# Output projection, layer norm and MLP of the first block in one stage, the MLP taking the residual before it is normalised

## The edit

out_stage, the norm between and mlp_stage become out_mlp_stage. As each feature tile of the residual is finished, it is multiplied by the norm's gain and the modulation (one column per tile and stream), split, and used as the MLP's operand; nothing is centred or scaled first. Two columns per stream (gain and bias) are appended to that operand, so each product with w1 also gives the product of w1 with them: layer 0 multiplies 512 and 260 columns instead of 512 and 256, layer 1 256 and 258 instead of 512. Each result is then evicted by VectorE as (product minus mean times the gain column), times the reciprocal deviation; ScalarE adds the bias column in its relu and squares that for the high part, while VectorE squares it too. The sums for mean and variance are matmuls within the first product (`between`), the variance being that of the residual less a shift, the mean of its first feature tile. VectorE and ScalarE normalise x itself for the residual within the first quarter. That quarter is peeled from the loops of VectorE and ScalarE, and TensorE's loops are written out. The scratch of the convolution moves to a tensor of its own.

```diff
...
-    out = gemm(core, f)[0:m, :]
+    out = bank(core, 2 * f, 1024)[0:m, :]
+    cuts = cuts or [(a, b, a) for a, b in parts(width)]
...
-        for a, b in parts(width):
-            pe.matmul(out[:, a:b], w_high[:, k, 0:m], high(k, a, b), start=(first and k == 0), stop=False, skip_group_check=True)
-            pe.matmul(out[:, a:b], w_high[:, k, 0:m], low(k, a, b), start=False, stop=False, skip_group_check=True)
-
+        for a, b, at in cuts:
+            to = out[:, at:at + b - a]
+            pe.matmul(to, w_high[:, k, 0:m], high(k, a, b), start=(first and k == 0), stop=False, skip_group_check=True)
+            pe.matmul(to, w_high[:, k, 0:m], low(k, a, b), start=False, stop=False, skip_group_check=True)
+
+    if between is not None:
+        between()
...
-        for a, b in parts(width):
-            mm = pe.matmul(out[:, a:b], w_low[:, k, 0:m], high(k, a, b), start=False, stop=(last and k == kts - 1),
+        for a, b, at in cuts:
+            mm = pe.matmul(out[:, at:at + b - a], w_low[:, k, 0:m], high(k, a, b), start=False, stop=(last and k == kts - 1),
                            skip_group_check=True)
...
+def out_mlp_stage(core, l):
...
     nc, both = core.nc, l == 0
     w = T if both else TX
+    merged, split, u = view(core, 0, KT), core.hidden, core.u
...
+    tile = lambda n: core.arena[:, n * T:(n + 1) * T]
+    pre, tmp, squares = (tile(n) for n in range(3))
+    total, square_total, shift, mean, rstd, half = core.total, *(tile(n) for n in range(9, 14))
+    y = [tile(14), tile(15)]
+    var = y[0]
+    gain, bias, res_bias = (core.seam[:, 16 * n:16 * n + 8 * ns].rearrange("p (k j) -> p k j", j=ns) for n in range(3))
+    res_gain, cols = core.seam[:, 48:56], core.seam[:, 56:60]
+    if both:
+        cuts = [(0, 512, 0), (512, T + 4, 512)]
+        pieces = [(a, b, lambda t, a=a, b=b: t[:, a:b]) for a, b in spans]
+        result = [lambda f, a=a, b=b: gemm(core, f)[:, a:b] for a, b in spans]
+    else:
+        cuts = [(0, 256, 0), (256, TX + 2, 512)]
+        two = lambda t: t[:, 0:TX].rearrange("p (g e) -> p g e", e=256)
+        pieces = [(0, TX, two)]
+        result = [lambda f: bank(core, 2 * f, 1024).rearrange("p (g e) -> p g e", e=512)[:, :, 0:256]]
+    extra = lambda f: bank(core, 2 * f, 1024)[:, T:T + 2 * ns]
+    use = lambda i, q: 4 + 8 * i + q // 2
+    evictions = lambda k: free[k % 2].at(k // 2 + 2)
+    def made(k):
+        return [] if k < 2 else [0, 1] if k == 2 else [k - 1]
...
         @block.tensor
         def _(pe):
             high, low = split.operands()
+            for g in range(KT):
+                product(core, pe, run_out, g // 4, g % 4, g // 2, g % 2, high, low, width=w,
+                        ready=lambda k: pe.wait_ge(s["merged_split"].sem, s["merged_split"].at(k + 1)))
+                if g == 1:
+                    pe.wait_ge(free[0].sem, evictions(0))
+                    for a, b in parts(w):
+                        mm = pe.matmul(gemm(core, 3)[:, a:b], core.ones, core.x[:, 0, a:b], start=True, stop=True)
+                    mm.then_inc(s["shift_summed"].sem, 1)
+            def sums():
+                step = core.flag("total_step")
+                pe.wait_ge(step.sem, step.at(KT))
+                for a, b in parts(w):
+                    mm = pe.matmul(gemm(core, 2)[:, a:b], core.ones, total[:, a:b], start=True, stop=True)
+                mm.then_inc(s["summed"].sem, 1)
+                pe.wait_ge(s["shift_ready"].sem, s["shift_ready"].at(1))
+                pe.wait_ge(s["square_step"].sem, s["square_step"].at(KT))
+                for a, b in parts(w):
+                    mm = pe.matmul(gemm(core, 3)[:, a:b], core.ones, square_total[:, a:b], start=True, stop=True)
+                mm.then_inc(s["square_summed"].sem, 1)
+            high, low = u.operands()
+            pe.wait_ge(s["gains_split"].sem, s["gains_split"].at(2))
+            for i in range(quarters):
+                for q in range(KT):
+                    product(core, pe, run, i, q, use(i, q), q % 2, high, low, cuts=cuts, between=sums if i == q == 0 else None,
+                            ready=lambda k: pe.wait_ge(s["u_split"].sem, s["u_split"].at(k + 1)))
+                for q in range(KT):
+                    product(core, pe, run, i, KT + q, use(i, KT + q), q % 2, lambda k, a, b: hidden_high[:, k, a:b],
+                            lambda k, a, b: hidden_low[:, k, a:b], width=w,
+                            ready=lambda k: pe.wait_ge(s["hidden_ready"].sem, s["hidden_ready"].at(8 * i + k + 1)))
         @block.scalar
         def _(act):
+            first_high_parts(core, act, run_out)
             for k in range(KT):
+                act.activation(split.high[:, k, 0:w], merged[:, k, 0:w], ACT.Copy).then_inc(s["merged_high"].sem, 1)
             scale_residual(core, act, l, 2, f"b_out{l}", spans)
+            act.wait_ge(s["gain_step"].sem, s["gain_step"].at(3))
+            for n, source in enumerate((gain, bias)):
+                act.activation(u.high[:, :, w + n * ns:w + (n + 1) * ns], source, ACT.Copy).then_inc(s["gain_step"].sem, 1)
+            for k in range(KT):
+                g = k + LEAD
+                if g < KT:
+                    high_part(core, act, run_out, g // 4, g % 4)
+                else:
+                    high_part(core, act, run, 0, g - KT)
+                act.wait_ge(free[k % 2].sem, evictions(k))
+                for j, (a, b) in enumerate(spans):
+                    ins = act.activation(u.high[:, k, a:b], core.x[:, k, a:b], ACT.Copy, scale=gain[:, k, j:j + 1])
+                ins.then_inc(s["u_high"].sem, 1)
+                if k == 1:
+                    act.wait_ge(s["shift_summed"].sem, s["shift_summed"].at(1))
+                    act.activation(shift[:, 0:w], gemm(core, 3, w), ACT.Copy, scale=1.0 / P).then_inc(s["shift_ready"].sem, 1)
+                for t in made(k):
+                    act.wait_ge(s["y_made"].sem, s["y_made"].at(t + 1))
+                    act.activation(y[t % 2][:, 0:w], y[t % 2][:, 0:w], ACT.Square).then_inc(s["squared"].sem, 1)
+            act.wait_ge(s["y_made"].sem, s["y_made"].at(KT))
+            act.activation(y[1][:, 0:w], y[1][:, 0:w], ACT.Square).then_inc(s["squared"].sem, 1)
+            act.activation(core.eps[:, 3:4], core.eps[:, 0:1], ACT.Ln)
+            act.wait_ge(s["var_step"].sem, s["var_step"].at(1))
+            act.activation(mean[:, 0:w], gemm(core, 2, w), ACT.Copy, scale=1.0 / D).then_inc(s["mean_ready"].sem, 1)
+            act.wait_ge(s["var_step"].sem, s["var_step"].at(3))
+            act.activation(rstd[:, 0:w], var[:, 0:w], ACT.Ln, bias=core.eps[:, 0:1]).then_inc(s["logged"].sem, 1)
+            act.wait_ge(s["logged"].sem, s["logged"].at(1))
+            act.activation(rstd[:, 0:w], rstd[:, 0:w], ACT.Exp, scale=-0.5).then_inc(s["rstd_step"].sem, 1)
+            act.activation(core.eps[:, 3:4], core.eps[:, 0:1], ACT.Relu)
+            for i, last in bodies(act, quarters, 1):
+                for q in range(KT):
+                    ahead(core, act, run, i, q, last)
+                    act.wait_ge(s["evicted"].sem, s["evicted"].at(q + 1) + 8 * i)
+                    for j, (a, b, _) in enumerate(pieces):
+                        ins = act.activation(tmp[:, a:b], pre[:, a:b], ACT.Relu, bias=cols[:, ns + j:ns + j + 1])
+                    ins.then_inc(s["relu_ready"].sem, 1)
+                    act.wait_ge(s["relu_ready"].sem, s["relu_ready"].at(q + 1) + 8 * i)
+                    act.activation(hidden_high[:, q, 0:w], tmp[:, 0:w], ACT.Square).then_inc(s["high_made"].sem, 1)
+                    if isinstance(i, int) and i == 0:
+                        act.wait_ge(s["normalised"].sem, s["normalised"].at(q + 1))
+                        for j, (a, b) in enumerate(spans):
+                            ins = act.activation(core.x[:, q, a:b], core.x[:, q, a:b], ACT.Identity, scale=res_gain[:, q:q + 1],
+                                                 bias=res_bias[:, q, j:j + 1])
+                        ins.then_inc(scaled.sem, 1)
+                for q in range(KT):
+                    ahead(core, act, run, i, KT + q, last)
         @block.vector
         def _(dve):
...
             for k in range(KT):
+                dve.wait_ge(s["merged_high"].sem, s["merged_high"].at(k + 1))
+                nc.vector.tensor_tensor(split.low[:, k, 0:w], merged[:, k, 0:w], split.high[:, k, 0:w].bitcast(F32),
+                                        ALU.subtract).then_inc(s["merged_split"].sem, 1)
+            step = s["gain_step"]
+            norm_gain, norm_bias = (col(core, f"ln1_{n}{l}", 0, KT).unsqueeze(2).to_broadcast([P, KT, ns]) for n in "gb")
+            mod = core.mod[l]
+            nc.vector.tensor_tensor(gain, mod[:, 32:40, 0:ns], norm_gain, ALU.mult).then_inc(step.sem, 1)
+            nc.vector.tensor_tensor(bias, mod[:, 32:40, 0:ns], norm_bias, ALU.mult).then_inc(step.sem, 1)
+            dve.wait_ge(step.sem, step.at(2))
```

(123 more changed lines are left out.)

157 lines of the change are left out of this document (55 added, 102 removed).

## What the kernel has to compute

```python
def sq_relu_mlp(u, w1, b1, w2, b2):
    return jnp.square(jax.nn.relu(u @ w1 + b1)) @ w2 + b2
...
    for l in range(DEPTH):
        with_ctx = l < DEPTH - 1
...
        x = layer_norm(alpha * x + g1 * y, ln1_g[l], ln1_b[l])
        x = layer_norm(alpha * x + g2 * sq_relu_mlp(x * (1.0 + sc2) + sh2, w1[l], b1[l], w2[l], b2[l]), ln2_g[l], ln2_b[l])
        if with_ctx:
            ctx = layer_norm(alpha * ctx + cg1 * yc, ln1_g[l], ln1_b[l])
            ctx = layer_norm(alpha * ctx + cg2 * sq_relu_mlp(ctx * (1.0 + csc2) + csh2, w1[l], b1[l], w2[l], b2[l]),
                             ln2_g[l], ln2_b[l])
```

## Where the time went without the edit

| | before |
|---|---|
| time, median of 3 | 3681.63 us (3680.53 to 3684.66) |
| profiled execution | 3686.76 us, span 3684.9 us |
| TensorE matmul busy | 3365.5 us, 91% of the span |
| VectorE, ScalarE, GpSimd busy | 1766.0, 1163.7, 1153.4 us |
| 1104 to 1142 us (layer 0, norm and modulation) | TensorE busy 15.04 of 38 us, granted clock 0.74 |
| 1142 to 1166 us (first product of the MLP) | TensorE busy 17.94 of 24 us, granted clock 0.62 |
| 1166 to 1650 us (the MLP of layer 0) | TensorE busy 468.06 of 484 us, VectorE 132.60, clock 0.99 |
| 2550 to 2582 us (layer 1, norm and modulation) | TensorE busy 14.31 of 32 us, granted clock 0.70 |
| 2582 to 2602 us (first products of the MLP) | TensorE busy 15.57 of 20 us, granted clock 0.71 |
| 2602 to 2920 us (most of the MLP of layer 1) | TensorE busy 308.53 of 318 us, VectorE 113.69, clock 0.98 |

### Profiler output for the unedited kernel

The page is one execution under the profiler, slowest core; times in us unless marked ns, Lnnn a source line. Parts: engine busy times, 40 slices in busy tenths (PEclk is TensorE's granted clock), DMA queues, the critical chain, the costliest instruction groups (busy, mean ns, idle before and its releaser), DMA issues. The chain is left out here.

```text
span 3684.9 us, 49267 instructions
## 1 busy us (share of the span) xinstructions
PE 3365.5 (91%) x18380; PEld 2683.7 (73%) x18380; DVE 1766.0 (48%) x2347; ACT 1163.7 (32%) x1722; POOL 1153.4 (31%) x573
## 2 busy tenths in 40 slices
PE   4999999799996999997799997997999979799998
PEld 3888577688875888886577566885777757588786
DVE  3769444612335231233787555124433367677525
ACT  1233333522225121222242334324322255323223
POOL 3423001432322222222442013442444424244442
PEclk8999999899997999999899997998999999899998
DMA  5222253022211212211222340332233321133232
GB/s 165 63 56 55 52 161 109 7 63 64 62 57 29 63 58 60 62 58 46 64 73 55 98 121 7 96 92 63 79 91 91 89 71 52 57 92 97 83 94 75
DMA packets 549122, 270.01 MB, mean 73 GB/s; under 512 B 55922, under 2 KB 547146, under 8 KB 548827
## 3 DMA queue, kind: packets, MB, share of 16 engines
q1 hardware_dynamic: 547330, 267.20, 25.6%
q10 hardware_dynamic: 889, 0.30, 0.0%
q0 software_dynamic: 736, 0.17, 0.0%
HBM read 265.50 MB, written 2.10 MB: 73 GB/s over the span
## 5 line engine op out<-in xcount | busy, mean ns | idle before, releaser
L374 POOL TENSOR_TENSOR weights_low<-weight_ring,weights_high 128x1024 fp32r<-128x1024 f32 (+1 forms) x408 | 979.4, 2402 | 1703.6 <-ACT weights_high L365 1662.9
L365 ACT ACTIVATE weights_high<-weight_ring 128x1024 fp32r<-128x1024 f32 (+1 forms) x408 | 410.5, 1009 | 1616.3 <-PE ps L455 1548.0
L449 PE MATMUL ps<-u_high,weights_high 128*128 128x512 f32 (+1 forms) x1440 | 535.8, 382 | 58.6 <-DVE u_low L756 42.4
L450 PE MATMUL ps<-u_low,weights_high 128*128 128x512 f32 (+1 forms) x1440 | 523.9, 374 | 0.0
L449 PEld LDWEIGHTS ps<-u_high,weights_high 128*128 128x128 f32 x1440 | 277.1, 192 | 125.8 <-issue 36.5
L449 PE MATMUL ps<-mlp_u_high,weights_high 128*128 128x512 f32 (+1 forms) x768 | 272.9, 368 | 53.5 <-DVE mlp_u_low L756 41.7
L455 PE MATMUL ps<-u_high,weights_low 128*128 128x512 f32 (+1 forms) x1440 | 318.9, 369 | 1.9 <-POOL weights_low L374 1.9
L450 PEld LDWEIGHTS ps<-u_low,weights_high 128*128 128x128 f32 x1440 | 277.7, 193 | 51.3 <-issue 3.5
L1106 DVE SCALAR_TENSOR_TENSOR arena<-arena,vectors 128x512 f32<-128x512 f32 x360 | 292.7, 864 | 31.9 <-DVE arena L1106 28.8
L455 PEld LDWEIGHTS ps<-u_high,weights_low 128*128 128x128 f32 x1440 | 248.9, 190 | 48.1 <-POOL weights_low L374 2.4
L449 PE MATMUL ps<-hidden_high,weights_high 128*128 128x512 f32 (+1 forms) x768 | 263.7, 357 | 15.4 <-DVE hidden_low L2323 15.4
(11 more groups left out here) (494 smaller groups left out, 5636.8 us busy)
## 6 DMA issues: line engine op xcount, KB each, us to landing
weight_ring<-in_w_in SPq DMA_DIRECT2D x262, 256.0 KB, 3.2
weight_ring<-in_w SPq DMA_DIRECT2D x256, 256.0 KB, 3.1
weight_ring<-in_w_mod SPq DMA_DIRECT2D x192, 256.0 KB, 3.9
weight_ring<-in_w_up SPq DMA_DIRECT2D x88, 256.0 KB, 3.1
weight_ring<-in_w_out SPq DMA_DIRECT2D x48, 256.0 KB, 3.1
weight_ring<-in_w_down SPq DMA_DIRECT2D x32, 256.0 KB, 3.1
weight_ring<-in_w_mla_out SPq DMA_DIRECT2D x32, 128.0 KB, 2.3
weight_ring<-in_w_conv_out SPq DMA_DIRECT2D x32, 128.0 KB, 2.3
```

Source lines behind the costliest of these rows:

```text
L365: act.activation(core.ring_high[:, split_slot(run, q), 0:n], core.ring[:, slot, 0:n], ACT.Copy).then_inc(core.high_ready.sem, 1)
L374: core.nc.gpsimd.tensor_tensor(core.ring_low[:, split_slot(run, q), 0:n], core.ring[:, (run.first + q) % SLOTS, 0:n], high.bitcast(F32), A ...
L449: pe.matmul(out[:, a:b], w_high[:, k, 0:m], high(k, a, b), start=(first and k == 0), stop=False, skip_group_check=True)
L450: pe.matmul(out[:, a:b], w_high[:, k, 0:m], low(k, a, b), start=False, stop=False, skip_group_check=True)
```

## Forecast, written ahead of the run

The prediction took TensorE to bound both layers; 90 us of seam less 13 left, 8 overload, 16 at weight changes and 8 for columns and narrower matmuls gave 45 us net, so 3637 us, range 3612 to 3662.

## On the chip

Faster: a run takes 1.4% less time than it did.

| | before | after |
|---|---|---|
| time, median | 3681.81 us (4 runs, 3680.53 to 3684.66) | 3631.33 us (4 runs, 3621.41 to 3635.21) |
| ratio | | 0.9858, 95% interval 0.9837 to 0.9878 |
| span of the profiled execution | 3684.9 us | 3633.4 us |
| TensorE, VectorE busy | 3365.5, 1766.0 us | 3357.7, 1948.2 us |

A forecast was written before the change was run, and what follows sets the result against it.

The forecast's parts named there:

- 90 us of seam: Between output projection and MLP: idle TensorE time, fallen clock included, 51 us in layer 0 and 39 in layer 1.
- 13 us of it left: At both seams: shift and sum matmuls, the last feature tile's wait and the chain to the first eviction remain, 13 us.
- 24 us for VectorE's overload and longer stalls: In the MLP: new VectorE work costs 8 us for overload and 16 us at changes from w1 to w2.
- 8 us for wider and narrower matmuls: In the MLP's products: the appended columns and layer 1's narrower matmuls cost 8 us.
- The wait for the last feature tile: At each seam: some five VectorE operations against 5 us of products that hide them, about 2 us a layer.
- 8 us for overload: Products with w1: VectorE needs 7.7 of 8.4 us in layer 0, about 6.3 of 5.5 in layer 1's first quarter.
- 16 for the eight changes of weights: At each of eight changes from w1 to w2 TensorE waits 2 us more, 16 us.
- TensorE stands nearly still only at the seam: Layer 0's MLP: TensorE is busy 468 of 484 us and nearly still only where norm and modulation lie between products.

## Review

### Why the prediction was right in its total, and where its steps were not

The prediction was 3637 us, in a range of 3612 to 3662; the kernel took 3631. It summed 90 us of seam, 13 us of it left, 24 us for VectorE's overload and longer stalls, and 8 us for wider and narrower matmuls, 45 us net. Measured were 50 us between the medians, at a ratio of 0.9858 (0.9837 to 0.9878).

**Main cause, right.** The kernel is faster because TensorE no longer stands between the output projection and the MLP while the norm is finished. By the traces the two seams fell from 51.4 and 39.0 us to 7.5 and 7.6, 75 us together. With the two sums moved ahead of the MLP's first product and TensorE made to wait for the finished deviation, and all else as in the changed kernel, they were 23.1 and 18.7 and the kernel was 0.4% slower (0.9901 of the kernel before). So 27 of the 75 us come from running products while sums and deviation are made, and the other 49, by difference, from work taken out of the chain: centring before the squares, the sum of the squares by 32 matmuls in layer 0 and 16 in layer 1 (12.45 and 9.50 us of TensorE), scaling, the affine pass and the modulation. No run separates these.

**What of the seam stays, somewhat low.** 13 us were forecast. Measured were 15.1 at the seams, 2.2 for the extra matmul that gives the shift and 1.7 of waits in the third products, 19 us. The wait for the last feature tile was put at 2 us a layer and was 3.2 and 4.1, where VectorE's passes in that chain were held by GpSimd (3.16 us for a sum of 0.96 in layer 0, 3.43 for two centring passes of 0.69 in layer 1), which the forecast had charged only within the MLP.

**Longer stalls between w1 and w2, right in size, wrong in their reason.** The forecast was 8 us for overload and 16 for the eight changes of weights; measured were 20.4 us more (22.3 before, 42.7 after). But the overload of the first quarter was put down to the sum of VectorE's passes, one held by GpSimd and two over x among them, and that sum is not what sets the period. With those two left out the kernel took 3631.94 us (0.9845) and the period stayed at 6.1 us, against 6.14. With GpSimd's pass over the weight block halved (half of the low part is then not made) it took 3599.09 (0.9764), and the period was 5.05 us with all of VectorE's passes in it. The cause is that VectorE's scaling of each evicted result starts within GpSimd's 2.40 us pass and is held until it ends: 2.48 us for 0.69. GpSimd's next pass starts 3.20 us after the end of a scaling, by way of ScalarE's four passes, and VectorE's next scaling 3.67 us after it, so they meet again each time. The period is 3.20 us, GpSimd's pass and 0.56 us to finish the scaling; with the pass halved the same sum gave the 5.05, and without the passes over x 6.10 (3.15, 2.40 and 0.55). The Trainium skill says under "SBUF — State Buffer", "SBUF: two separate sides", that a VectorE operation with two inputs in SBUF and a GpSimd operation that reads SBUF lock a shared pair of ports for the whole instruction, and the later one blocks. The traces agree: 2.48 us beside GpSimd's pass of 2.39, 1.38 beside 1.29, 0.69 alone.

**The clock was missing from the price of a stall.** TensorE stood 3.3 us in front of the first products with w2, and the granted clock over the 18 us around was 0.91; with GpSimd's pass halved it stood 2.2 us there, and the clock was granted in full. Of the six later stalls of the MLPs five then fell by 2.6 us, 1.1 of idle time and 1.5 of clock, and one by 1.1, as the clock fell there all the same behind 2.0 us. A wait on TensorE costs 1.5 us more than its length where it brings the clock down, but its length alone does not decide whether it does: without the passes over x, three stalls of 2.7 us in layer 0 cost 4.5 to 4.6 us and a fourth cost 3.0. What decides it is open.

**The gaps between quarters, missed altogether.** Before, TensorE stood 6.3, 4.9 and 6.3 us at the three returns of its MLP loop in layer 0, 17.5 us that the change took away by writing the loop out. The forecast said that TensorE stands nearly still only at the seam; but of the 484 us of that MLP it was idle for 16, and 11.5 of them, in three waits for "issue", are these gaps. Written out in the kernel before, the loop alone gave 0.9942 (0.9925 to 0.9958). It is not the loop as such: put back into the changed kernel for quarters two to four, it was loaded once and cost nothing (0.984, 0.9824 to 0.9857). It is where the loop lies: with 32 two-column matmuls in front of it the old loop lost its gaps (0.9956, 0.9939 to 0.9972), and its instruction loads in the stretch of 400 us fell from 23 to none. The Trainium skill gives TensorE 128 KiB of instruction memory, in blocks of 16 KiB ("Runtime: NRT & Kernel Launch", "Instruction fetch mechanics"). An estimate from that page: eight blocks. The body is some 6.2 blocks, estimated from the traces, and touches seven or eight by where it starts; before, nine were loaded on each pass. That the position decides is shown; why the body fits at one place and not at the other is open. The same section speaks of a window of two pages outside which a taken branch must fetch; the trace does not agree for TensorE, as a body of over six blocks was repeated with no load.

**The pace of the products, put too low.** 8 us were forecast for appended columns and layer 1's halved matmuls; 14 us were measured. The halving was cheap: in layer 1 products with w1 took 5.68 us against 5.62 with w2. But products with w2, whose shape did not change, also went from 5.49 to 5.62 us and from 8.35 to 8.40, which makes 5 of the 14. Writing the loop out is not the reason, since neither the loop put back (5.62) nor the old loop written out (5.49) moved it. Nor is it the code alone: with the old loop moved, the same instructions of layer 1 with w2 took 5.60 us per product in the first quarter and 5.49 in the second, and the kernel before went from 5.49 to 5.60 for its last eight products; both changes came at a stall between w1 and w2. But in layer 0 the old stage ran its w2 products at 8.35 us in every run and the new one at 8.40, so the change has a part in it. What sets the pace is open.

Put together, the forecast's own terms as measured give 90 - 19 - 20 - 14 = 37 us where it had 45, and the gaps that it missed add 17.5: 54 us by the traces. It had put the seam's rest and the pace 6 us each too low and the stalls 4 too high, and a gain that it did not foresee made up for that: that the total came so close is in part luck.

### What to carry to other kernels

A norm between two matrix products need not be finished before the second: apply the gain to the raw residual, let the product run, and correct mean and deviation at the eviction. Price the eviction by the engine that shares ports with it and by TensorE's clock, not by adding up passes. And look at "issue" waits at the returns of long loops before crediting a rewrite: a third of this one's difference came from a loop that no longer reloads its instructions.

### What the runs showed of the hardware

- Products of the same shape ran at 229 or at 234 ns per matmul of 512 columns, at a granted clock of 1.00 in both, and within a stage changed from one to the other only behind a stall. That is 2%, and what sets it was not found.
- Stalls of the same length on TensorE (2.0, 2.7 or 3.3 us) in some cases brought the clock to its lower level and in others did not, and cost 1.5 us more where they did.
- A TensorE loop of some 6.2 instruction blocks of 16 KB either stays loaded or is loaded anew on each pass, by its position: 23 block loads in 400 us and 4.9 to 6.3 us per return, or none. 32 tiny matmuls in front of it decided which.
- Halving a GpSimd pass from 2.40 to 1.29 us for the 128 weight blocks of the MLP saved 0.9% of the whole kernel, though GpSimd was busy for only 32% of the span.
- Taking 1.3 us of passes off VectorE in a period of 6.14 us changed it by 0.04 us, since the next held pass grew by 0.4 and an idle wait of 0.8 appeared.
